# Reordering ScalarE, VectorE and GpSimd around a blocked SwiGLU on TensorE

### Which function is being tuned?

```python
def rmsnorm(x, g):
    y = x * lax.rsqrt(jnp.mean(x * x, axis=-1, keepdims=True) + EPS)
    return y * g

def swiglu(x, w_gate, w_up, w_down):          # 1024 -> 2816 -> 1024
    return (jax.nn.silu(x @ w_gate) * (x @ w_up)) @ w_down

for layer in range(2):
    x = x + 0.5 * swiglu(rmsnorm(x, ffn1_norm[layer]), ...)
    x = x + mixer(rmsnorm(x, mix_norm[layer]), ...)
    x = x + 0.5 * swiglu(rmsnorm(x, ffn2_norm[layer]), ...)
```

### What was edited?

In a block, ScalarE now does both copies of `q3`, `q7` and `c21` ahead of the two splits of their step, and both copies of `p1` right behind the first; `q7` has two places, used in turn. VectorE does a split first and then the additions of the block before; the addition into `p1` moves from step 3 to step 4. GpSimd makes T2, and issues T4 and T1, for the first half and then for the second. In the tail, the fourth weight piece is split ahead of the sums of X, and the next splits and sums stand in another order. Left out of the diff below: the place of `q7_1`, further uses of `q7_place`, the tail of the first SwiGLU on ScalarE.

```diff
@@ -658,10 +662,8 @@
                 for kp in range(2):
                     split("P7", kp)
                     pool.tensor_tensor(place(pair_b, kp), place(pair_b, kp), place(pair_a, kp), ALU.add).then_inc(t2_ready, 1)
-                for kp in range(2):
                     pool.wait_ge(t2_ready, 2 * u + kp + 1)
                     pool.dma_start(place(pair_c, kp), place(pair_b, kp), accum_op=ALU.add).then_inc(t4_landed[kp], 16)
-                for kp in range(2):
                     from_b12(pair_a, kp).then_inc(t1_landed[kp], 16)
 
             def feed_forward(f):
@@ -844,6 +846,7 @@
                     turned(n, (4, 5))
                     turned(n, (6, 7))
                     split_hi(p + 2)
+                    split_hi(p + 3)
                     for j in range(2):
                         for b in range(TB):
                             act.wait_ge(x_arrived[2 * j], 16)
@@ -853,15 +856,15 @@
                     split_hi(p + 2)
                     turned(n, (4, 5))
                     turned(n, (6, 7))
+                    split_hi(p + 3)
                     if n == 3:
                         chunk_squares(f - 1, 1)
                     else:
                         for b in range(TB):
                             act.wait_ge(xo_added, 8 * (n == 5) + TB + b + 1)
                             square(b, 1)
-                split_hi(p + 3)
+                split_hi(p + 4)
                 column_root(n)
-                split_hi(p + 4)
                 sum_hi(f, "X3")
                 sum_hi(f, "X7")
                 split_hi(p + 5)
@@ -899,43 +902,48 @@
                 was = UNITS[q - 1] if q else None
                 z, a = role(f, q, "Z"), role(f, q, "A")
                 for s in range(7):
-                    for b in range(2):
-                        if q == 0 and (s, b) == (0, 0):
-                            for tb in range(TB):
-                                tail_out(f, tb)
-                        split_hi(at_ + 2 * s + b + 2)
-                        if s == 1:
-                            act.wait_ge(unit_done, at_ + 2)
-                            if i:
-                                act.wait_ge(h1_made, u)
-                            else:
-                                act.wait_ge(slo_ready, 4 * f + 3)
-                            act.activation(p1_place(i)[:, b, :], bank[z[b]][:, :], ACT.Copy).then_inc(p1_copied, 1)
-                        if s == 2:
+
+                    if s == 2:
+                        for b in range(2):
                             act.wait_ge(unit_done, at_ + 4)
                             act.wait_ge(rcol_ready, FFNS[f][2] + 1)
                             if i:
                                 act.wait_ge(h2_made, u)
                             act.activation(q3_place(i)[:, b, :], bank[a[b]][:, :], ACT.Copy, scale=rneg[:, b:b + 1])\
                                 .then_inc(q3_copied, 1)
-                        if s == 3 and q == 0:
-                            hidden(f, None, b)
-                        if s == 3 and was and was[0] == "U":
-                            hidden(f, was[1], b)
-                        if s == 4:
+                    if s == 4:
+                        for b in range(2):
                             act.wait_ge(unit_done, at_ + 8)
-                            if i:
-                                act.wait_ge(h_turned, tile_no(f, i - 1, 3) + 1)
+                            if i < 2:
+                                act.wait_ge(slo_ready, 4 * f + 4)
                             else:
-                                act.wait_ge(slo_ready, 4 * f + 4)
-                            act.activation(q7[:, b, :], bank[a[b]][:, :], ACT.Copy, scale=rneg[:, 2 + b:3 + b]).then_inc(q7_copied, 1)
-                            if was and was[0] == "U":
-                                hidden(f, was[1], 2 + b)
-                        if s == 5:
+                                act.wait_ge(h_turned, tile_no(f, i - 2, 3) + 1)
+                            act.activation(q7_place(i)[:, b, :], bank[a[b]][:, :], ACT.Copy, scale=rneg[:, 2 + b:3 + b])\
+                                .then_inc(q7_copied, 1)
+                    if s == 5:
+                        for b in range(2):
                             act.wait_ge(unit_done, at_ + 10)
                             if not i:
                                 act.wait_ge(h_turned, tile_no(f, None, 1) + 1)
                             act.activation(c21_place(i)[:, b, :], bank[z[b]][:, :], ACT.Copy).then_inc(c21_copied, 1)
+                    for b in range(2):
+                        split_hi(at_ + 2 * s + b + 2)
+                        if q == 0 and (s, b) == (0, 0):
+                            for tb in range(TB):
+                                tail_out(f, tb)
+                        if (s, b) == (1, 0):
+                            for c in range(2):
+                                act.wait_ge(unit_done, at_ + 2)
+                                if i:
+                                    act.wait_ge(h1_made, u)
+                                else:
+                                    act.wait_ge(slo_ready, 4 * f + 3)
+                                act.activation(p1_place(i)[:, c, :], bank[z[c]][:, :], ACT.Copy).then_inc(p1_copied, 1)
+                        if s == 3 and q == 0:
+                            hidden(f, None, b)
+                        if s in (3, 4) and was and was[0] == "U":
+                            hidden(f, was[1], 2 * (s - 3) + b)
+                        if s == 5:
                             act.wait_ge(c11_added, u + b + 1)
                             act.activation(p1_place(i)[:, b, :], p1_place(i)[:, b, :], ACT.Silu, scale=rcol[:, b:b + 1])\
                                 .then_inc(g1_acted, 1)
@@ -1268,16 +1276,15 @@
                     turned_lo(n, k)
                 if n == 0:
                     split_lo(p + 2)
+                split_lo(p + 3)
                 x_sums(f)
-                split_lo(p + 3)
                 column_mean(n)
+                split_lo(p + 4)
+                column_invert(n)
                 sum_lo(f, 0)
-                column_invert(n)
-                split_lo(p + 4)
-                sum_lo(f, 1)
-                sum_lo(f, 2)
                 split_lo(p + 5)
-                sum_lo(f, 3)
+                for s in range(1, 4):
+                    sum_lo(f, s)
 
             def tail_out(f, tb):
 
...
@@ -1333,19 +1340,10 @@
                 was = UNITS[q - 1] if q else None
                 a, second = role(f, q, "A"), role(f, q, "B")
                 for s in range(7):
+                    if s == 1 and was and was[0] == "U":
+                        block_before(f, was[1], 2)
+                        block_before(f, was[1], 3)
                     for b in range(2):
-                        if q == 0 and (s, b) == (0, 0):
-                            for tb in range(TB):
-                                tail_out(f, tb)
-                        if was and was[0] == "U" and s < 2:
-                            block_before(f, was[1], 2 * s + b)
-                        if was and was[0] == "D" and (s, b) == (0, 0):
-                            column_adds(f, was[1], 1)
-                        if s == 3:
-                            dve.wait_ge(unit_done, at_ + 6)
-                            dve.wait_ge(p1_copied, u + b + 1)
-                            dve.tensor_tensor(p1_place(i)[:, b, :], bank[second[b]][:, :], p1_place(i)[:, b, :], ALU.add)\
-                                .then_inc(c11_added, 1)
                         if (s, b) == (6, 0):
                             for c in range(2):
                                 dve.wait_ge(unit_done, at_ + 12)
@@ -1353,6 +1351,13 @@
                                 dve.tensor_tensor(c21_place(i)[:, c, :], bank[a[c]][:, :], c21_place(i)[:, c, :], ALU.add)\
                                     .then_inc(c21_added, 1)
                         split_lo(at_ + 2 * s + b + 2)
+                        if q == 0 and (s, b) == (0, 0):
+                            for tb in range(TB):
+                                tail_out(f, tb)
+                        if was and was[0] == "U" and s == 0:
+                            block_before(f, was[1], b)
+                        if was and was[0] == "D" and (s, b) == (0, 0):
+                            column_adds(f, was[1], 1)
                         if f == 0 and q == 0 and (s, b) == (1, 0):
                             dve.wait_ge(vec_turned, 2)
                             dve.tensor_copy(vec[:, FIRST:NVEC], bank[7][:, 0:NVEC - FIRST]).then_inc(vec_ready, 1)
@@ -1361,6 +1366,11 @@
                             hidden(f, None, b)
                         if s in (3, 4) and was and was[0] == "U":
                             hidden(f, was[1], 2 * (s - 3) + b)
+                        if s == 4:
+                            dve.wait_ge(unit_done, at_ + 6)
+                            dve.wait_ge(p1_copied, u + b + 1)
```

(12 more changed lines are left out.)

### What did one profiled run look like?

The page is one execution under the profiler, slowest core; times in us unless marked ns, Lnnn a source line. Parts: engine busy times, 40 slices in busy tenths (PEclk is TensorE's granted clock), DMA queues, the critical chain, the costliest instruction groups (busy, mean ns, idle before and its releaser), DMA issues. The chain is left out here.

```text
span 1897.3 us, 21442 instructions
## 1 busy us (share of the span) xinstructions
PE 1814.0 (96%) x8265; PEld 1474.0 (78%) x8265; DVE 1077.3 (57%) x1220; ACT 856.9 (45%) x1225; POOL 386.4 (20%) x304
## 2 busy tenths in 40 slices
PE   8999999999999899999999999999999989999999
PEld 6777877888668677877877778778888877778777
DVE  4666356368864766446446673573556366653652
ACT  6554244247764655235246552453312265542541
POOL 0431021028860222022002220220013002310310
PEclk9999999999999999999999999999999999999999
DMA  5666266223113366346325662562233316563561
GB/s 158 142 142 161 69 144 163 67 78 89 56 35 111 71 164 170 107 91 175 112 67 123 155 158 86 133 157 77 84 96 99 113 47 151 134 171 73 134 178 45
DMA packets 144593, 217.54 MB, mean 115 GB/s; under 512 B 8096, under 2 KB 59500, under 8 KB 144492
## 3 DMA queue, kind: packets, MB, share of 16 engines
q1 hardware_dynamic: 116940, 153.24, 24.8%
q0 software_dynamic: 27520, 62.92, 19.7%
q10 hardware_dynamic: 32, 0.01, 0.0%
HBM read 193.08 MB, written 2.10 MB: 103 GB/s over the span
## 5 line engine op out<-in xcount | busy, mean ns | idle before, releaser
L1186 DVE TENSOR_TENSOR w_lo<-raw,w_hi 128x1024 fp32r<-128x1024 f32 x444 | 605.5, 1365 | 609.5 <-ACT w_hi L781 608.1
L781 ACT ACTIVATE w_hi<-raw 128x1024 fp32r<-128x1024 f32 x444 | 469.9, 1059 | 869.4 <-PE bank L1689 697.5
L1687 PE MATMUL bank<-w_hi,xg_hi 128*128 128x512 f32 x800 | 322.8, 404 | 34.7 <-ACT q L931 16.3
L1689 PE MATMUL bank<-w_hi,xg_lo 128*128 128x512 f32 x800 | 316.1, 395 | 0.0
L1688 PE MATMUL bank<-w_lo,xg_hi 128*128 128x512 f32 x800 | 316.0, 395 | 0.0
L652 POOL DMA_DIRECT2D raw<-in_ffn_w_up x80 | 110.1, 1668 | 952.7 <-DVE w_lo L1186 952.7
L1687 PE MATMUL bank<-w_hi,h_hi 128*128 128x512 f32 x704 | 275.6, 392 | 0.0
L1689 PE MATMUL bank<-w_hi,h_lo 128*128 128x512 f32 x704 | 274.1, 389 | 0.0
L1688 PE MATMUL bank<-w_lo,h_hi 128*128 128x512 f32 x704 | 273.9, 389 | 0.0
L1687 PE MATMUL bank<-w_hi,s_hi 128*128 128x512 f32 x480 | 192.8, 402 | 29.6 <-ACT turn L938 28.4
L1687 PEld LDWEIGHTS bank<-w_hi,xg_hi 128*128 128x128 f32 x800 | 152.9, 191 | 77.8 <-ACT q L931 23.9
(11 more groups left out here) (225 smaller groups left out, 2141.0 us busy)
## 6 DMA issues: line engine op xcount, KB each, us to landing
raw<-in_ffn_w_down SPq DMA_DIRECT2D x88, 512.0 KB, 4.5
raw<-in_ffn_w_gate SPq DMA_DIRECT2D x80, 512.0 KB, 4.4
raw<-in_ffn_w_up POOLq DMA_DIRECT2D x80, 512.0 KB, 9.3
raw<-in_ffn_w_up SPq DMA_DIRECT2D x40, 512.0 KB, 8.4
raw<-raw POOLq DMA_DIRECT2D x40, 512.0 KB, 6.5
raw<-in_od_w_in SPq DMA_DIRECT2D x24, 512.0 KB, 3.7
raw<-in_ev_w_in SPq DMA_DIRECT2D x20, 512.0 KB, 3.7
raw<-in_ffn_w_gate SPq DMA_DIRECT2D x16, 256.0 KB, 2.9
```

The lines of the kernel that those rows point to most:

```text
L781: act.activation(w_hi[:, stage(n), :], raw[:, one.slot, :], ACT.Copy).then_inc(whi_ready, 1)
L1186: dve.tensor_tensor(w_lo[:, stage(n), :], raw[:, pieces[n].slot, :], raws(w_hi[:, stage(n), :]), ALU.subtract)\
L1687: pe.matmul(dst, a[0], b[0], start=start, stop=False, skip_group_check=more)
L1689: return pe.matmul(dst, a[1], b[0], start=False, stop=stop, skip_group_check=more)
```

### How fast was the old version?

| | before |
|---|---|
| median of 3 runs | 1895.66 us (1893.91 to 1897.34) |
| the profiled execution: its time, its span | 1899.1 us, 1897.3 us |
| busy: PE, DVE, ACT, POOL | 1814.0 (96%), 1077.3 (57%), 856.9 (45%), 386.4 (20%) us |
| matmuls on L1687, those with xg_hi / with s_hi / with h_hi | mean 404 / 402 / 392 ns |
| DMA share of 16 engines from 1110 to 1135 us (end of a block) | 0.97, 248 GB/s |
| DMA share from 1135 to 1160 us (the down projection after it) | 0.32, 91 GB/s |
| PE busy from 1110 to 1135 us | 23.39 of 25.00 us |

### What was expected?

The prediction took TensorE, busy for 96% of the span, to set the end. From 1895.7 us it took 44.7 (c21, q7) and 8 (tail) and added 12 of new waits: 1855 us, range 1838 to 1880.

### Did it help?

New time over old: 0.9898, so faster.

| | before | after |
|---|---|---|
| median of 4 runs | 1896.50 us (1893.91 to 1898.82) | 1877.32 us (1874.15 to 1879.59) |
| ratio, 95% interval | | 0.9898 (0.9878 to 0.9918) |
| span of the profiled execution | 1897.3 us | 1874.8 us |
| PE busy | 1814.0 us | 1804.9 us |

A forecast was written before the change was run, and what follows sets the result against it.

The forecast's parts named there:

- 44.7 us of waits: TensorE's waits for the copies of c21 (28.4 us) and q7 (16.3 us), expected to go with copies ahead of splits.
- the wait for c21: TensorE waiting on ScalarE's copy of c21, behind T1's second-half split: 28.4 us in 18 waits, blamed on the copy's place.
- The new waits, put at 12 us: In the 20 blocks, TensorE waiting for late low halves as T1 lands: 0.6 us per block, 12 us in all.
- the order starts T4 one add earlier, 2.39 us: GpSimd's half-by-half order starts the first T4 transfer about one add earlier, nearly covering the 4.02 us between T1's halves.
- The feared other side: T4's second half queues behind T1's first: 4.02 us in each of 20 blocks, about 1915 us; slower given 0.04.
- The tail, put at 8 us: In the tail, a low half put ahead of four sums of X: 8 of 16.3 us go, the rest returning as waits.

### Why was the prediction wrong: the copies of q3 hold up the head of a chain?

**The main cause.** The change took 19.2 us off where 41 us were forecast, because it moved the copies of q3 ahead of the splits along with those of q7 and c21. With the copies of q3 alone put behind the splits again, the changed kernel took 1840.2 us instead of 1877.3; with the copies of q3 alone moved ahead, the kernel before took 1920.3 us instead of 1896.2. So this part costs 37.1 us in the changed kernel and 24.1 us in the old one. Without it the same change brings about 57 us (1897.0 to 1840.2 us).

**How it costs.** The split behind the copies of q3 is that of the first half of T3, one of the four summed weights, and it is the head of a long chain in a block: low half on VectorE, add into T2 on GpSimd, T4 transfer, split, product. The split waits for TensorE to free its place, and ScalarE could take it up at once; with the copies first it is busy for 1.27 us. The first add into T2 then starts 14.6 us into the block instead of 13.5. T4's second half was split 30.6 us into a block instead of 29.2 in one case, and 2.5 to 2.7 us later in the same block of the three other SwiGLUs. TensorE's waits for that half were 20.8 us in all, against 1.7 with the copies of q3 behind; those for h_lo (the low part of a hidden tile), whose release stands on VectorE behind the split of T2's second half, were 20.5 against 13.1.

**The step that failed.** The prediction said that with both copies ahead of the splits, and two places for q7, 44.7 us of waits would go, and counted no cost for it. The waits did go, all of them. But moving a copy ahead of a split delays that split by the copy, and the three cases are not alike: the splits behind q7 and c21 are those of T4 and T1, which waited for DMAs in the kernel before; the one behind q3 waits for no DMA but starts the chain that issues them. The prediction does not mention q3, so its price, 37.1 us, stood at nothing in the sum, without a reason.

**Which part removed the wait for c21.** The prediction put it down to the copy's place, and left the landing of T1 to GpSimd's order. Either removes this wait. With the GpSimd order alone changed, and the copy still behind the split, the kernel took 1872.7 us, and the wait for c21 (28.4 us) was gone: T1's second half landed early enough (in one block it was split 33.9 us after the start, with no wait for its DMA, and before at 35.0 us, with one). With the copy moved and GpSimd's old order in the changed kernel it was gone too, but TensorE then waited 21.0 us for T1's second half itself, so the place alone only moves it. The new place of q7 does matter: with the order alone, q7 still cost 17.1 us.

**The new waits, put at 12 us.** The place was wrong and the size too small. The prediction set 0.6 us per block for late low halves, from the landings of T1. T1 brought none. h_lo brought 15.8 us more, since T2's second half comes later: the half-by-half order puts two issues between the adds (h_lo waits of 20.4 us with that alone), and the copies of q3 come first (17.7 us with that alone, 4.7 before). T4's second half brought 20.8 us (1.7 with q3 behind the splits), all in the first and fourth block (U0 and U3) of each SwiGLU, and took back there what q7 had given: the four U3 together changed by 0.0 us.

**That the order starts T4 one add earlier, 2.39 us.** The mechanism was right: with the new order alone in the kernel before, T4's first half is issued 16.24 us into a block instead of 19.46, 3.2 us earlier. The old order in the changed kernel costs 14.5 us, with q3 behind the splits 8.6 us. The feared other side, T4's second half behind T1's first, exists, but it is far smaller than 4.02 us in each of 20 blocks: 2.6 us in eight of them, and 1.7 us in all once q3 is behind the splits. With both adds first and T4 and T1 by halves behind them the kernel took the most, 1923.6 us: that order pays only where the queue starts early.

**The tail, put at 8 us.** The split ahead of the sums of X took 14.2 us off the four tails, and the first three pieces of U0 behind them became 10.4 us longer, 6.9 us of it a wait for h_tail: 3.8 us net. The term was mis-sized by the return, which the prediction expected as waits on the sums and put too low. The change also moved the work on h_tail behind a split; which of the two makes the wait, no run shows.

**The clock.** Some of the 37.1 us are not waits. The mean granted clock is 0.990 after the change and 0.996 with q3 behind the splits; (1 - 0.990) x 1874.8 and (1 - 0.996) x 1839.2 are 18.7 and 7.4 us, so by this estimate some 11 us come back by the clock, where the waits for T4's second half are gone. TensorE's busy time agrees: 1804.9 us after the change, 1793.6 with q3 behind.

**What the sum left out besides.** The forecast counted waits only: 44.7 and 8 us out, 12 us in, 40.7 us less. With q3 behind the splits TensorE's idle time fell by 37.7 us from the kernel before (83.3 to 45.6), near that figure, and its busy time by another 20.4 us (1814.0 to 1793.6), for which the sum had no term. With q3 ahead the two fell by 13.4 and 9.1 us. So two omissions pull against each other, q3 and the busy time, and that the measured time still lies within the forecast range owes something to luck.

### What carries over to other kernels?

When work is moved ahead in an in-order queue, look at what it is moved ahead of: ask for each instruction that it delays which engine's chain begins there. Here the copies of q7 and c21 passed splits that had waited for a DMA, and the kernel with those moved and q3 left behind was the fastest of those timed; the copies of q3 passed a split that starts the DMAs, and cost 37 us. And when two parts of a change act on one wait, undo each alone before the gain is given to either: here one part was worth 24 us by itself, and another took 37 away.

### What did the runs show of the hardware?

A wait of some three microseconds on TensorE can cost about as much again, by the clock. In the changed kernel, the fourth block (U3) of the first SwiGLU: windows with their length, the busy time of PE, PEld, DVE, ACT, POOL, then the granted clock (PEclk), the DMA share and GB/s; and the matmuls of the same stretch.

```profile
254.00:258.00 4.00, 1.56 (x7) 0.94 (x5) 0.61 (x1) 1.70 (x3) 0.00 (x0) 1.00 0.92 165
258.00:262.00 4.00, 3.33 (x8) 2.65 (x9) 3.57 (x4) 3.44 (x5) 0.00 (x0) 0.50 0.90 306
262.00:266.00 4.00, 4.00 (x14) 3.10 (x13) 1.90 (x4) 1.67 (x2) 0.00 (x0) 0.64 0.87 314
266.00:270.00 4.00, 4.00 (x19) 3.34 (x18) 1.84 (x2) 1.68 (x2) 0.00 (x0) 1.00 0.04 17
```

```profile
258.67 0.80 PE L1697 MATMUL bank<-w_hi,xg_hi 128*128 128x512 f32 x1 [3.12 <-DVE w_lo L1194]
259.27 0.63 PE L1698 MATMUL bank<-w_lo,xg_hi 128*128 128x512 f32 x1
259.69 0.63 PE L1699 MATMUL bank<-w_hi,xg_lo 128*128 128x512 f32 x1
```

After a wait of 3.12 us the clock is at 0.50, its lower level (1.2 GHz), and the matmuls start 0.43 us apart instead of 0.23. The piece that begins there (P4's second) took 5.29 us and the next 3.17, where 2.72 is the rule. Not every such wait is followed by it: in the same block of the kernel with both adds first, TensorE waited 3.37 us at the same place, and the piece behind it took 2.85.

GpSimd and VectorE also slow each other, and the one that starts second pays. VectorE's split takes 1.23 us by itself; started beside a running add of GpSimd, it took 2.08 and 2.91 us in the block of the kernel before from 1188.6, and ended 1.1 us after the add, while the adds kept 2.40 and 2.39 us. The other way round, in the changed kernel with GpSimd's old order, an add that started 0.03 us behind a split took 3.44 us and ended 2.26 us after the split, which kept its 1.23 us. The Trainium skill's page "GPSIMD Engine Reference" (section "8. Key points") says that GpSimd shares its SBUF interfaces with VectorE and contends with VectorE instructions that have two SBUF inputs; the trace agrees, since the split reads two inputs from SBUF, while a GpSimd add that started 0.15 us behind a VectorE addition with one input from PSUM kept its 2.39 us.

The 3.23 us of GpSimd's second add after the change are another matter. In the block of the changed kernel that starts at 1170.8 it runs from 1189.49 to 1192.72, and the DMA issue ahead of it from 1188.76 to 1190.30: its record begins 0.81 us before the issue ends, and it ends 2.42 us after that. With q3 behind the splits it took 3.24 us in the same place, where no split ran when it started. So the longer time need not be VectorE's doing.
